# Expert stage entered while the last gate-table block is still being stored

## The diff under test

The last block's store no longer counts toward the wait at the end of the pair stage. It signals `kept`, which lives on into the expert stage, and its source is put at the far end of SBUF. The buffers of the expert stage that lie over that source are ordered to be those written late: `xg`, `done`, the second pair of `up_hi` and `up_lo`, `s_hi`, `s_lo` and `xo`. Whoever first writes these or reads the table waits for `kept`: SyncE ahead of the first gate loads (the first up loads now come ahead of those), ScalarE ahead of the load of `xg`, VectorE ahead of the clearing, which moves from the start of the stage into window 0, ahead of the first product with the gates. TensorE's wait for the clearing moves from ahead of its first transposes to ahead of the first output matmuls. VectorE's wait for `fg` moves from the start to the places where `fg` is used.

```diff
@@ pair_stage
-        whole = [sb(f"whole{i}", [P, P, P]) for i in range(2)]
+        last_whole = (blocks - 1) % 2
+        whole = [ctx.enter_context(nc.sbuf_tensor(f"whole{i}", [P, P, P], F32,
+                                                  side="right" if i == last_whole else None)) for i in range(2)]
...
-                             whole[b % 2][:, :, :]).then_inc(stored[b % 2], 16)
+                             whole[b % 2][:, :, :]).then_inc(
+                                 stored[b % 2] if b < blocks - 1 else kept, 16)
             for i in range(2):
-                sp.wait_ge(stored[i], 16 * ((blocks + 1 - i) // 2))
+                sp.wait_ge(stored[i], 16 * ((blocks - i) // 2))
@@ expert_stage, SyncE
+            def fetch_up(w, j, chunk):
                 uplo_done[j].wait(sp, w)
                 sp.dma_start(upr[j][:, :], up_rows[bass.ts(chunk, P), :]).then_inc(upr_in[j], 16)
             for j in range(2):
                 fetch_down(0, j, j)
             for j in range(2):
-                fetch(0, j, j)
+                fetch_up(0, j, j)
+            sp.wait_ge(kept, 16)
+            for j in range(2):
+                fetch_gates(0, j, j)
@@ TensorE
                 if 0 in blocks_of:
+                    pe.wait_ge(e["cleared"], 8)
...
-            pe.wait_ge(e["cleared"], 8)
             turn_down(0, 0, 0)
@@ ScalarE, window
                 gelu(w, 0)
+                if w == 0:
+                    act.wait_ge(kept, 16)
+                    load(0)
...
             load_normed(0)
-            load(0)
@@ VectorE, window
                 low_part(w, turn, 0)
                 some(2)
+                if w == 0:
+                    dve.wait_ge(kept, 16)
+                    for j in range(2):
+                        for t in (s_hi[1][j], s_lo[1][j], up_hi[1][j], up_lo[1][j]):
+                            V.memset(t[:, :].bitcast(F32), 0.0).then_inc(e["cleared"], 1)
                 by_gate(w, 0)
...
             def finish(n):
+                dve.wait_ge(e["fg_in"], 16)
...
-            for j in range(2):
-                for t in (s_hi[1][j], s_lo[1][j], up_hi[1][j], up_lo[1][j]):
-                    V.memset(t[:, :].bitcast(F32), 0.0).then_inc(e["cleared"], 1)
...
-            dve.wait_ge(e["fg_in"], 16)
             set_rows(0, 0)
```

More of the change, by code:

```diff
@@ L1055, in _, with pair_stage @@
             body(NB - 1, True, True, more=False, last=True)
-def pair_stage(nc, io, g_dram, pair_t, blocks):
+def pair_stage(nc, io, g_dram, pair_t, blocks, kept):
     GROUP, BY_ACT = 8, 2
@@ L1209, in _, with expert_stage @@
                 copy_out(blocks - 1, ROUNDS - 1, m, q)
-def expert_stage(nc, io, ident, x1_dram, xn_dram, g_dram, xt_hi, xt_lo, expert, gate, blocks, out):
+def expert_stage(nc, io, ident, x1_dram, xn_dram, g_dram, xt_hi, xt_lo, expert, gate, blocks, out, kept):
     T, D = io["x"].shape
@@ L1232, in expert_stage @@
     assert NH % 4 == 0 and ALONE >= 0 and ALONE % 2 == 0 and TD // 2 <= 512
-    held = []
+    held = [kept]
     with ExitStack() as ctx:
@@ L1246, in expert_stage @@
         fg = sb("fg", [P, D])
-        xg = sb("xg", [P, D])
-        done = sb("done", [P, D])
         xng = sb("xng", [P, D])
@@ L1260, in expert_stage @@
         upr = [sb(f"upr{j}", [P, D]) for j in range(2)]
-        up_hi = [[sb(f"up_hi{w}{j}", [P, D], F32R) for j in range(2)] for w in range(2)]
-        up_lo = [[sb(f"up_lo{w}{j}", [P, D], F32R) for j in range(2)] for w in range(2)]
+        up_hi = [[sb(f"up_hi0{j}", [P, D], F32R) for j in range(2)]]
+        up_lo = [[sb(f"up_lo0{j}", [P, D], F32R) for j in range(2)]]
         gw = [sb(f"gw{j}", [P, TD]) for j in range(2)]
         pr = [sb(f"pr{j}", [P, TD]) for j in range(2)]
+        xg = sb("xg", [P, D])
+        done = sb("done", [P, D])
+        up_hi.append([sb(f"up_hi1{j}", [P, D], F32R) for j in range(2)])
+        up_lo.append([sb(f"up_lo1{j}", [P, D], F32R) for j in range(2)])
         s_hi = [[sb(f"s_hi{w}{j}", [P, TD], F32R) for j in range(2)] for w in range(2)]
@@ L1294, in fetch_down, with fetch_gates @@
                 sp.dma_start(raw[j][:, :], down_rows[bass.ts(chunk, P), :]).then_inc(raw_in[j], 16)
-            def fetch(w, j, chunk):
+            def fetch_gates(w, j, chunk):
                 pg_done[j].wait(sp, w)
@@ L1312, in _ @@
                     fetch_down(w, j, w * 2 + j)
-                    fetch(w, j, w * 2 + j)
+                    fetch_gates(w, j, w * 2 + j)
+                    fetch_up(w, j, w * 2 + j)
             t_done[0].wait(sp, WINDOWS)
@@ L1672, in build @@
             front.close()
-            pair_stage(nc, io, g_dram, pair_t, NB - gathered)
-        expert_stage(nc, io, ident, x1_dram, xn_dram, g_dram, xt_hi, xt_lo, expert, gate, gathered, out)
+            kept = nc.alloc_semaphore("gates_kept")
+            pair_stage(nc, io, g_dram, pair_t, NB - gathered, kept)
+        expert_stage(nc, io, ident, x1_dram, xn_dram, g_dram, xt_hi, xt_lo, expert, gate, gathered, out, kept)
 def shape_constants(np, T):
```

## The computation

```python
s_top, i_top = lax.top_k(sub, 16)                  # both halves of the product keys
best, flat = lax.top_k(cand, 16)
expert = i1 * 128 + i2                             # (tokens, 8 heads * 16)
gates = jax.nn.softmax(best, axis=-1)
u = jnp.take(down, expert, axis=0)                 # per block of 128 tokens
act = jax.nn.gelu(jnp.einsum('td,ted->te', x, u))
out = jnp.einsum('te,ted->td', gates * act, jnp.take(up, expert, axis=0))
return rms_norm(x1 + out, final_g)
```

## Baseline

| what | value |
|---|---|
| median of 3 executions | 3268.58 us (3267.91 to 3273.13) |
| profiled execution | 3267.3 us |
| span in the profile | 3265.4 us |
| TensorE busy | 3027.4 us (93%) |
| VectorE busy | 2661.3 us (82%) |
| chain that ended last, TensorE `pj` L1363 / `ob` L1382 | 26% / 25% |
| last gate store, issue to landing | 25.6 us |
| store's rate while it runs alone | about 348 GB/s |
| TensorE granted clock, 1296 to 1325 us / 1325 to 1350 us / 1350 to 1375 us | 0.53 / 0.52 / 1.00 |
| 1430 to 1630 us: TensorE / VectorE busy | 199.96 / 194.79 us |

### One profiled run, no edit

The page is one execution under the profiler, slowest core; times in us unless marked ns, Lnnn a source line. Parts: engine busy times, 40 slices in busy tenths (PEclk is TensorE's granted clock), DMA queues, the critical chain, the costliest instruction groups (busy, mean ns, idle before and its releaser), DMA issues.

```text
span 3265.4 us, 49989 instructions
## 1 busy us (share of the span) xinstructions
PE 3027.4 (93%) x18363; PEld 2648.8 (81%) x18363; DVE 2661.3 (82%) x5006; ACT 902.3 (28%) x1364; POOL 995.2 (30%) x825
## 2 busy tenths in 40 slices
PE   7999999699994687599999999999999999999998
PEld 5776777487784676599999999999999999999997
DVE  3565556158889897599999999999999999999954
ACT  3223332122221666122222232222222222222222
POOL 0000000000000000455455555555555555555500
PEclk9999999799997888799999999999999999999999
DMA  6000004111110365998899889898888999989931
GB/s 224 20 19 26 19 26 174 64 40 39 39 39 1 91 183 179 336 331 313 319 323 325 313 333 331 324 323 319 323 318 317 343 321 321 326 318 323 320 112 66
DMA packets 282900, 692.04 MB, mean 212 GB/s; under 512 B 26664, under 2 KB 111916, under 8 KB 282800
## 3 DMA queue, kind: packets, MB, share of 16 engines
q0 software_dynamic: 112896, 411.09, 36.0%
q1 hardware_dynamic: 167888, 272.60, 23.3%
q10 hardware_dynamic: 2016, 7.34, 0.6%
HBM read 632.23 MB, written 58.72 MB: 212 GB/s over the span
## 4 chain that ended last, share of the span: by engine, by line
PE 54%; DVE 3%; issue 1%; DMA 1%; ACT 0%; SPq 0%; DVEq 0%; PEldq 0%
PE pj L1363 26%; PE ob L1382 25%; PE tr L1353 3%; DVE xg L1524 2%; DVE xo L1551 1%; DMA fg<-in_final_g 1%; DVE dt_lo L1529 0%; DVE xo L1644 0%; DVE pr L1535 0%; DVE s_lo L1544 0%; ACT L1496 0%; ACT L1494 0%; DVEq L1234 0%; ACT ring L1491 0%; SPq L1301 0%
## 5 line engine op out<-in xcount | busy, mean ns | idle before, releaser
L1329 POOL DMA_INDIRECT ring<-in_peer_down,rows x384 | 478.7, 1247 | 824.0 <-issue 469.1
L1329 POOL DMA_INDIRECT ring<-in_peer_up,rows x384 | 483.0, 1258 | 343.4 <-DVE xg L1524 159.3
L1524 DVE SCALAR_TENSOR_TENSOR xg<-ring,weight,xg 128x1024 f32<-128x1024 f32 x384 | 493.6, 1285 | 21.3 <-DVE xg L1524 1.4
L1382 PE MATMUL ob<-up_hi,s_hi 128*128 128x512 f32 x1300 | 507.7, 391 | 0.7 <-DVE xo L1551 0.4
L1382 PE MATMUL ob<-up_lo,s_hi 128*128 128x512 f32 x1300 | 506.4, 390 | 0.0
L1382 PE MATMUL ob<-up_hi,s_lo 128*128 128x512 f32 x1300 | 506.0, 389 | 0.0
L1363 PE MATMUL pj<-xt_hi,dt_hi 128*128 128x320 f32 x2048 | 477.5, 314 | 0.0
L1363 PE MATMUL pj<-xt_lo,dt_hi 128*128 128x320 f32 x2048 | 466.9, 309 | 0.0
L1363 PE MATMUL pj<-xt_hi,dt_lo 128*128 128x320 f32 x2048 | 466.7, 309 | 0.0
L1517 DVE SCALAR_TENSOR_TENSOR ring<-ring,xng 128x1024 f32<-128x1024 f32 x384 | 455.0, 1220 | 1.6 <-DMA ring<-in_peer_down,rows 1.6
L1551 DVE TENSOR_TENSOR xo<-ob,xo 128x1024 f32<-128x1024 f32 x325 | 395.5, 1220 | 37.1 <-PE ob L1382 36.6
(11 more groups left out here) (269 smaller groups left out, 3949.8 us busy)
## 6 DMA issues: line engine op xcount, KB each, us to landing
raw<-in_peer_down SPq DMA_DIRECT2D x129, 512.0 KB, 9.4
upr<-in_peer_up SPq DMA_DIRECT2D x128, 512.0 KB, 7.6
gate_scratch<-whole SPq DMA_DIRECT2D x5, 8192.0 KB, 25.6
gw<-gate_scratch SPq DMA_DIRECT2D x128, 320.0 KB, 6.1
weights<-in_w_in SPq DMA_DIRECT2D x7, 2048.0 KB, 14.7
weights<-in_peer_wq SPq DMA_DIRECT2D x4, 2048.0 KB, 8.0
ring<-in_peer_down,rows POOLq DMA_INDIRECT x384, 7.1
ring<-in_peer_up,rows POOLq DMA_INDIRECT x384, 7.2
```

Source lines behind the costliest of these rows:

```text
L1329: nc.gpsimd.indirect_dma_start(buf[:, :], None, table, bass.IndirectOffsetOnAxis(ap=index, axis=0)).then_inc(arrived, 16)
L1382: last = mm(OB[(par + tb) % 2][:, d], a[turn][j][:, tok], u[turn][j][:, d], start=(n == 0), stop=(n == 5))
L1524: V.scalar_tensor_tensor(xg[:, :], slot, weight[:, k:k + 1], xg[:, :], ALU.mult, ALU.add).then_inc(read.sem, 1)
```

## On the chip

Change in run time: +0.23%.

| | before | after |
|---|---|---|
| median of 11 executions each | 3272.16 us | 3279.16 us |
| lowest to highest | 3267.63 to 3275.94 | 3276.39 to 3283.68 |
| ratio after / before | | 1.0023, 95% interval 1.0016 to 1.0031 |
| span in the profile | 3265.4 us | 3279.8 us |
| issue of the last gate store, in the span | 1295.71 us | 1302.95 us |

The change makes the kernel slower, by about 7 us. The 11 executions of the kernel before have a median 3.6 us above that of the first three.

The account below looks back on a forecast made before the run. TensorE, almost never idle in the expert stage, was taken to set the pace, so only the gap before it could pay. Base 3268.6 plus 3.7 us for later output matmuls, rounded down to 3272 us; range 3259 to 3278.

Parts of the forecast that it names:

- the sum for TensorE's first output matmuls: Expert stage, window 0: low part out at 1339.8 + 11.2 + 6.9 of clearing = 1357.9, against 1354.25, a loss of 3.7 us.
- The engines cross the boundary at once: Start of the expert stage: both waits removed, engines cross near 1297 us instead of starting at 1322.4.
- The first down tiles land behind the store, as the queue keeps its order: Start of the expert stage: down tiles share the store's queue, so the first lands at 1335.4 us.
- Eight row gathers and the normed tokens, issued while the store runs, push its end out by 12 to 14 us: Last gate store: 4.2 MB of gathers plus 0.5 MB of tokens move its end from 1321.3 to about 1334 us.
- The low part of the first down tile is out 4 us earlier, 4.4 us after the tile has landed: Start of the expert stage: tile lands at 1335.4 us, low part out at 1339.8 instead of 1343.9.
- The three steps that the prediction lists behind the landing: Between first down tile's landing and its low part: transposes 2.0, cast 1.0, subtraction 1.2 us.
- 11.2 us of VectorE's other work and 6.9 of clearing, so the output matmuls lose 3.7 us: Window 0: VectorE's work and clearing follow the low part; output matmuls wait until 1357.9 us, against 1354.25.
- TensorE stands about 8 us, which may cost 1 to 2 us of lower clock: Ahead of the first output matmuls: TensorE idle about 8 us, with a possible clock cost of 1 to 2 us.
- Nothing behind it gets shorter: Rest of the expert stage: no time regained, as TensorE sets the pace to the end.
- Rounded down, as the store and the gathers may overlap: Final sum: 3268.6 + 3.7 rounded down to 3272 us, as the engines may overlap store and gathers somewhat.
- The base: Time of the kernel before that the forecast started from: 3268.6 us.

## Afterwards

### Why the prediction missed

**The main cause.** The change makes the kernel about 7 us slower (1.0023, 1.0016 to 1.0031) because VectorE's clearing of the second buffers, 6.9 us, moved from a place where it cost nothing (VectorE had 13.2 us to wait for the final gain behind it) into the first window, ahead of TensorE's first output matmuls. With only the clearing put back to the start, behind its wait for the store, the kernel took 0.9995 (0.9985 to 1.0005) of the time before. So the late clearing costs about 9 us by these ratios, and 8.5 by the profiles. With the clearing early the first output matmul starts 57.2 us after the issue of the last gate-table store, with it late at 64.2, after TensorE has stood 8.1 us; and the 24 output matmuls behind that stand took 7.47 us instead of 5.64, 1.8 more. The early start gave back only 1.4 us of it in the profiles (by the ratios 1.6, not clear of nothing), since the last store grew from 25.6 to 39.8 us and the first down tile came behind it.

**The step that failed** is the sum for TensorE's first output matmuls. The prediction had them start 3.7 us late and entered nothing for the lower clock behind TensorE's stand, though it named 1 to 2 us. They started 5.6 us late, and the lower clock cost 1.9 us more. The mechanism, clearing that now stands ahead of the output matmuls, was right; its terms were too small.

Point by point:

- *The engines cross the boundary at once.* Right: 2.4 us after the last store's issue instead of 26.7.
- *The first down tiles land behind the store, as the queue keeps its order.* Right. The first landed 41.2 us after the store's issue, 1.4 behind the store; on ScalarE's queue both landed within 8.5 us of their own issue while the store ran. The Trainium skill, "DMA: Bandwidth & Descriptors", section "Queues, rings and completion order", states that each DMA engine consumes a queue's descriptors in ring order and takes turns between queues; these two runs agree.
- *Eight row gathers and the normed tokens, issued while the store runs, push its end out by 12 to 14 us.* Near in size, in part by luck: 14.2 us, of which 11.5 are sharing (37.1 us against 25.6 with the source's start address repaired). It was the gathers that shared: the normed tokens were issued 43.3 us after the store, 3.5 behind its landing. The other 2.7 us were not foreseen: the new place of the source starts 224 bytes past a multiple of 256, which made an undisturbed store 30.3 us instead of 25.6. The Trainium skill, "DMA: Bandwidth & Descriptors", section "How a descriptor splits into AXI transactions", says that a descriptor not starting on 256 bytes costs extra beats; the runs agree, at 290 instead of 348 GB/s. But neither part set the result alone: with the gathers held until the store had landed, the store took 31.2 us and the kernel still 1.0021 (1.0012 to 1.0031) of the time before, since VectorE then stood 7.3 us for rows and normed tokens ahead of the clearing.
- *The low part of the first down tile is out 4 us earlier, 4.4 us after the tile has landed.* It came 2.7 us earlier, as the tile landed 1.5 us later than reckoned. The three steps that the prediction lists behind the landing add up to 4.2 us, not 4.4; measured were 4.3.
- *11.2 us of VectorE's other work and 6.9 of clearing, so the output matmuls lose 3.7 us.* Too small. They lost 5.6 us: the low part was out 1.4 us later than reckoned, then it took 11.6 us to the clearing and 7.0 from there to the first output matmul.
- *TensorE stands about 8 us, which may cost 1 to 2 us of lower clock.* It stood 8.1 us, and the clock was left out of the sum. The granted clock was 0.50, the lower of TensorE's two levels (1.2 GHz), for the first output matmuls behind the stand, and the 24 took 7.47 us against 5.62 before the change: 1.9 us. The Trainium skill, "TensorE: Matmul & The Clock Gate", section "What's actually happening", says that the throttled clock is the default and activity lifts it; the rows agree.
- *Nothing behind it gets shorter.* Right within 0.4 us: TensorE was 7.5 us behind at the third group of transposes and 7.1 at the end.
- *Rounded down, as the store and the gathers may overlap.* Wrong in direction: 5.6 and 1.9 us, less 0.4 regained, make the 7.1 that the profile has behind the last store's issue. So the predicted loss was half of the measured one, and a slowdown beyond 0.2% had a chance of only 0.22.
- *The base.* The 3272 us forecast stood on a median of 3268.6 from three executions; eleven have 3272.2. That is 3.6 of the 7.2 us between forecast and result; the other 3.6 are the terms above. Single executions of the kernel before spread over 8 us, and spread of that size can arise far ahead of the change: one group of matmuls in a stage common to both kernels took 94.5 us in the profile before and 101.3 in the profile after.

What the change held that was good was its smallest part. With only VectorE's wait for the final gain moved to its first use, and every store still waited for, the kernel took 0.9990 (0.9981 to 1.0000) of the time before, at the edge of what the timing can tell, and 3.3 us less in the profile.

### What to carry to other kernels

When a wait is taken from a stage's start, follow what stood in its shadow: 6.9 us of clearing were free while VectorE had to wait for another transfer behind them anyway, and cost more than 8 once they stood ahead of TensorE's next work. A long transfer left in flight delays everything issued on its own queue, and is itself delayed by whatever the next stage issues early, so the data needed first should go on another queue (alone that gave back 2 to 3 us here), and what has to wait for the transfer should be work that no other engine waits for. And an early start is worth only what the next bound leaves. With the gathers held and the clearing early, 9.0 us gained at the first output matmul became 2.7 at the end, as the next down tile came late; with only the wait for the final gain moved, 10.3 us became 3.3, as gathered rows came late.

### What the runs showed of the hardware

- An 8 MB store in 512-byte pieces, its SBUF source 224 bytes past a multiple of 256, ran at about 290 GB/s (30.3 us), one on the multiple at 348 (25.6 us). 224 bytes of padding brought it back.
- SyncE itself stood: the issue of the first down tile behind the 8 MB store took 34.5 us of its time (25.8 where the gathers were held; 0.84 for both tiles before the change), so the up tiles, the gates and `xo` were issued only 37.4 to 40.7 us after the store. The same transfers on ScalarE's queue took 0.4 and 1.1 us to issue.
- Eight gathers of 512 KB, issued while the store ran, each landed in 8.4 to 9.8 us, against 4.4 to 6.7 at the start of the stage before: they got their share at once, and the store took longer (39.8 us; 31.2 with the gathers held).
